# Two-fold symmetric split of the 1024-point token transform, with earlier weight loads and moved store waits

## The edit

The sequence table of 1024 by 512 cosines and sines is replaced by four tables of 256 input rows. DVE folds the input of the transform twice, in place, while the even projections still run (`fold`): token t with 1024 - t, then t with 512 - t, which leaves four sets of 256 inputs, for even and odd outputs of cosine and sine, and one left-over input (token 256) that enters as a product with a single row. The channel product is then taken of the folded tokens, with only the cosine or only the sine table. DVE merges the four results with stride 2. Apart from that, the modulation weights are issued in setup, the first tile's square and root are done in modulation, and the wait for the last stores of the output projection is taken by SP, ACT and POOL in the routing stage, where the buffers are used again.

```diff
 class Setup(Stage):
...
     def sync(self, sp):
         m, io = self.m, self.m.io
-        sp.dma_start(m.st[:, 0:KT], io["c"].rearrange("o (p k) -> (o p) k", k=KT)).then_inc(self.loaded, 16)
-        sp.dma_start(m.st[:, KT:2 * KT], io["c_ctx"].rearrange("(p k) -> p k", k=KT)).then_inc(self.loaded, 16)
+        sp.dma_start(m.kv[:, 0:KT], io["c"].rearrange("o (p k) -> (o p) k", k=KT)).then_inc(self.loaded, 16)
+        sp.dma_start(m.kv[:, KT:2 * KT], io["c_ctx"].rearrange("(p k) -> p k", k=KT)).then_inc(self.loaded, 16)
+        self.modulation.load_weights(sp)
...
+    def load_weights(self, sp):
+
+        w = self.m.io["ada_w"][self.layer].rearrange("(p k) n -> p k n", k=KT)
+        for k in range(KT):
+            sp.dma_start(self.chunk(k), w[:, k, 0:self.COLS]).then_inc(self.pair[k // 2], 16)
+
     def sync(self, sp):
         m, io, L = self.m, self.m.io, self.layer
-        w = io["ada_w"][L].rearrange("(p k) n -> p k n", k=KT)
-        for k in range(KT):
-            sp.dma_start(self.chunk(k), w[:, k, 0:self.COLS]).then_inc(self.pair[k // 2], 16)
...
 
     def act(self, act):
         m, L = self.m, self.layer
+        self.norm.square(act, 0)
+        self.norm.root(act, 0)
         act.wait_ge(self.ready, 1)
...
+        self.norm.variance(dve, 0)
         dve.wait_ge(self.spread, 2)
         v.tensor_copy(m.bc[:, D:2 * D], m.ps[:, BANK:3 * BANK])
+        self.norm.inverse(dve, 0)
...
         for t in range(NT + 2):
-            if t < NT:
-                x = m.st[:, (t % 2) * D:(t % 2 + 1) * D]
+            if self.first <= t < NT:
                 if self.layer:
                     act.wait_ge(self.x_new, t + 1)
-                else:
-                    act.wait_ge(self.xl[t % 2], 16 * (t // 2 + 1))
-                act.drain()
-                a.activation(m.mx[:, LT * QW:LT * QW + D], x, ACT.Square, accum_out=m.ss[:, t:t + 1]).then_inc(self.squared, 1)
-                act.wait_ge(self.varied, t + 1)
-                a.activation(m.rstd[:, t:t + 1], m.rstd[:, t:t + 1], ACT.Sqrt).then_inc(self.rooted, 1)
+                self.square(act, t)
+                self.root(act, t)
...
         dve.wait_ge(self.done, 12)
         bias = m.st[:, 0:512].rearrange("p (g n) -> p g n", g=4)
         for t in range(NT):
+            if t % 3 == 0:
+                dve.wait_ge(self.done, 14 + t)
+                self.fourier.fold(dve, t // 3)
             tmp = m.st[:, 512 + (t % 2) * 512:1024 + (t % 2) * 512].rearrange("p (g n) -> p g n", g=4)
...
+    SEQ_AT, CHANNEL_AT = 18432, 18432 + 1536
+    E_AT, O_AT, EVEN_AT, END_AT, ENDS_AT, END_ROW_AT = 1536, 2049, 2570, 3090, 3100, 3360
...
     def sync(self, sp):
-        m, io = self.m, self.m.io
-        w = m.w
-        sp.dma_start(w[:, 256:256 + LT * 1024], io["dft_seq"]).then_inc(self.tables, 16)
         self.out.load_weights(sp)
 
-    CHANNEL_AT, MID_AT, SMALL_AT = 18432, 18688, 18704
-
     def load_tables(self, sp):
 
-        w, io = self.m.w, self.m.io
-        sp.dma_start(w[:, self.CHANNEL_AT:self.CHANNEL_AT + 256], io["dft_channel"]).then_inc(self.channel_in, 16)
-        sp.dma_start(w[:, self.MID_AT:self.MID_AT + LT], io["dft_mid"]).then_inc(self.channel_in, 16)
-        sp.dma_start(w[:, self.SMALL_AT:self.SMALL_AT + CT * 512], io["dft_ctx"]).then_inc(self.channel_in, 16)
+        m, io, row = self.m, self.m.io, self.ENDS_AT
+        sp.dma_start(m.w[:, self.CHANNEL_AT:self.CHANNEL_AT + 256], io["dft_channel"]).then_inc(self.channel_in, 16)
+        sp.dma_start(m.w[:, self.SEQ_AT:self.SEQ_AT + 1536], io["dft_seq"]).then_inc(self.channel_in, 16)
+        sp.dma_start(m.bc[:, self.EVEN_AT:self.EVEN_AT + 2 * 257], io["dft_even"]).then_inc(self.channel_in, 16)
+        sp.dma_start(m.bc[0:1, row:row + 257], io["dft_end"]).then_inc(self.channel_in, 16)
+        sp.dma_start(m.gt[:, D:2 * D], io["dft_ctx"]).then_inc(self.channel_in, 16)
+
+    def fold(self, dve, g):
+
+        v, bc, H, Q = self.nc.vector, self.m.bc, self.H, self.Q
+        f = self.m.mx[:, (4 + g) * TOK:(4 + g) * TOK + SEQ]
+        e, o = bc[:, self.E_AT:self.E_AT + H + 1], bc[:, self.O_AT:self.O_AT + H]
+        v.tensor_tensor(e[:, 1:H], f[:, 1:H], f[:, SEQ - 1:H:-1], ALU.add)
+        v.tensor_tensor(o[:, 1:H], f[:, 1:H], f[:, SEQ - 1:H:-1], ALU.subtract)
+        v.tensor_copy(e[:, 0:H + 1:H], f[:, 0:H + 1:H])
+        dve.drain()
+        v.tensor_tensor(f[:, 0:Q], e[:, 0:Q], e[:, H:Q:-1], ALU.add)
+        v.tensor_tensor(f[:, Q:2 * Q], e[:, 0:Q], e[:, H:Q:-1], ALU.subtract)
+        v.tensor_tensor(f[:, 2 * Q + 1:3 * Q], o[:, 1:Q], o[:, H - 1:Q:-1], ALU.subtract)
+        v.tensor_tensor(f[:, 3 * Q + 1:SEQ], o[:, 1:Q], o[:, H - 1:Q:-1], ALU.add)
+        v.tensor_copy(f[:, 3 * Q:3 * Q + 1], o[:, Q:Q + 1])
+        v.tensor_copy(bc[:, self.END_AT + g:self.END_AT + g + 1], e[:, Q:Q + 1])
+
+    def quarter(self, j):
+
+        return self.m.ht[:, j * 512:(j + 1) * 512]
 
     def spectrum(self, t):
 
         return self.m.ht[:, t * 1024:(t + 1) * 1024]
 
+    def end_row(self):
+        return self.m.bc[0:1, self.END_ROW_AT:self.END_ROW_AT + 512]
+
+    def ctx_bank(self, t):
+        return 6 if t == LT else 4
+
     def pe(self, pe):
-        m, te = self.m, self.nc.tensor
-        pe.wait_ge(self.channel_in, 48)
-        for t in range(NT):
-            if t >= 2:
-                pe.wait_ge(self.spread_a, t - 1)
-                pe.wait_ge(self.spread_d, t - 1)
-            b = 2 * (t % 2) * BANK
+        m, te, Q = self.m, self.nc.tensor, self.Q
+        pe.wait_ge(self.channel_in, 80)
+        channel = m.w[:, self.CHANNEL_AT:self.CHANNEL_AT + 256]
+        for g in range(4):
+            last = te.matmul(m.bank(4)[0:1, g * P:(g + 1) * P], m.bc[:, self.END_AT + g:self.END_AT + g + 1], channel[:, 0:P],
+                             start=True, stop=True)
+        last.then_inc(self.channel, 1)
+        for j in range(8):
+            if j >= 4 and j % 2 == 0:
+                pe.wait_ge(self.spread_a, j // 2)
+            if j >= 4 and j % 2 == 1:
+                pe.wait_ge(self.spread_d, j // 2 - 1)
+            for g in range(4):
+                at = (4 + g) * TOK + j * P
+                last = te.matmul(m.bank(j % 4)[:, g * P:(g + 1) * P], m.mx[:, at:at + P],
+                                 channel[:, j // 4 * P:(j // 4 + 1) * P], start=True, stop=True)
+            last.then_inc(self.channel, 1)
+        for t in range(LT, NT):
+            if t == LT + 1:
+                pe.wait_ge(self.spread_a, 1)
+            b = self.ctx_bank(t) * BANK
             for g in range(4):
                 last = te.matmul(m.ps[:, b + g * 256:b + (g + 1) * 256],
-                                 m.mx[:, (4 + g) * TOK + t * P:(4 + g) * TOK + (t + 1) * P], m.w[:, self.CHANNEL_AT:self.CHANNEL_AT + 256],
+                                 m.mx[:, (4 + g) * TOK + t * P:(4 + g) * TOK + (t + 1) * P], channel,
                                  start=True, stop=True)
             last.then_inc(self.channel, 1)
-        pe.wait_ge(self.spread_a, NT)
-        pe.wait_ge(self.spread_d, NT)
-        pe.wait_ge(self.tables, 16)
-        seq = m.w[:, 256:256 + LT * 1024].rearrange("p (t s n) -> p t s n", t=LT, s=2)
+        pe.wait_ge(self.spread_a, 5)
+        pe.wait_ge(self.spread_d, 4)
+        tab = lambda i: m.w[:, self.SEQ_AT + i * Q:self.SEQ_AT + (i + 1) * Q]
+        even = lambda j: m.bc[:, self.EVEN_AT + j * (Q + 1):self.EVEN_AT + (j + 1) * (Q + 1)]
         for g in range(4):
-            b = 3 * (g % 2)
+            b, c = 3 * (g % 2), slice(g * P, (g + 1) * P)
+            if g == 1:
+                pe.wait_ge(self.spread_a, 7)
+                pe.wait_ge(self.spread_d, 6)
             if g >= 2:
                 pe.wait_ge(self.folded, g - 1)
-            for t in range(LT):
-                last = te.matmul(m.bank(b + 1), self.spectrum(t)[:, g * 256 + P:(g + 1) * 256], seq[:, t, 1, :],
-                                 start=(t == 0), stop=(t == LT - 1))
+            for odd in range(2):
+                for j in range(2):
+                    last = te.matmul(m.bank(b + 1)[:, odd * Q:(odd + 1) * Q], self.quarter(4 + 2 * odd + j)[:, c],
+                                     tab(2 + 2 * odd + j), start=(j == 0), stop=(j == 1))
             last.then_inc(self.sine, 1)
-            for t in range(LT):
-                te.matmul(m.bank(b), self.spectrum(t)[:, g * 256:g * 256 + P], seq[:, t, 0, :],
-                          start=(t == 0), stop=(t == LT - 1))
-            for t in range(LT):
-                last = te.matmul(m.bank(b + 2, 1), self.spectrum(t)[:, g * 256:g * 256 + P],
-                                 m.w[:, self.MID_AT + t:self.MID_AT + t + 1], start=(t == 0), stop=(t == LT - 1))
+            for j in range(2):
+                te.matmul(m.bank(b, Q + 1), self.quarter(j)[:, c], even(j), start=(j == 0), stop=False)
+            te.matmul(m.bank(b, Q + 1), self.end_row()[:, c], m.bc[0:1, self.ENDS_AT:self.ENDS_AT + Q + 1],
```

(112 more changed lines are left out.)

## What the kernel has to compute

```python
def modulation(cond, w, b):
    m = jax.nn.silu(cond) @ w + b
    return jnp.split(m[..., None, :], MOD_CHUNKS, axis=-1)

def fourier_mix(f):                       # f: (1, 1024, 512) latent, (1, 256, 512) context
    b, L, _ = f.shape
    fg = f.astype(jnp.float32).reshape(b, L, FOURIER_GROUPS, FOURIER_GROUP_W)
    y = jnp.fft.fft2(fg, axes=(1, 3), norm="ortho").real
    return y.astype(f.dtype).reshape(b, L, D_FOURIER)

def even_mixer(h, w_in, w_s, b_s, w_out):
    u, v, f = jnp.split(h @ w_in, [D_GMLP, 2 * D_GMLP], axis=-1)
    mixed = jnp.concatenate([gmlp_spatial_gating(u, v, w_s, b_s), fourier_mix(f)], axis=-1)
    return mixed @ w_out
```

## Baseline

| | |
|---|---|
| time, median of 3 | 3054.61 us (3051.25 to 3058.05) |
| the profiled execution | 3052.33 us, span 3050.6 us |
| PE busy | 2820.5 us, 92% of the span |
| DVE, ACT, POOL busy | 1122.2, 1187.8, 981.3 us |
| granted PE clock, mean | 0.965 of full speed |
| moved by DMA | 709.59 MB, mean 233 GB/s |

### Its profile

The page is one execution under the profiler, slowest core; times in us unless marked ns, Lnnn a source line. Parts: engine busy times, 40 slices in busy tenths (PEclk is TensorE's granted clock), DMA queues, the critical chain, the costliest instruction groups (busy, mean ns, idle before and its releaser), DMA issues.

```text
span 3050.6 us, 44421 instructions
## 1 busy us (share of the span) xinstructions
PE 2820.5 (92%) x12351; PEld 1223.7 (40%) x12352; DVE 1122.2 (37%) x1822; ACT 1187.8 (39%) x1333; POOL 981.3 (32%) x953
## 2 busy tenths in 40 slices
PE   4999999898999999999949998889899999999994
PEld 1455544443333333333315544445433333333331
DVE  2313125523333333333326723745513333333333
ACT  1210112213555555555522003742125555555550
POOL 1100010065455555445520000100165555545452
PEclk7999999899999999999979999999899999999997
DMA  8430266437988889999667102023178899999995
GB/s 337 180 154 1 114 232 236 169 126 270 364 291 295 285 290 322 376 374 327 171 187 268 39 0 59 1 72 140 47 275 298 295 366 351 374 380 363 365 324 188
DMA packets 154378, 709.59 MB, mean 233 GB/s; under 512 B 38498, under 2 KB 39806, under 8 KB 97980
## 3 DMA queue, kind: packets, MB, share of 16 engines
q1 hardware_dynamic: 93540, 541.53, 45.3%
q0 software_dynamic: 58160, 157.64, 19.6%
q10 hardware_dynamic: 2600, 9.45, 0.8%
HBM read 622.55 MB, written 121.51 MB: 244 GB/s over the span
## 4 chain that ended last, share of the span: by engine, by line
PE 80%; DMA 10%; ACT 3%; DVE 3%; issue 3%; DVEq 1%; POOLq 1%; ACTq 0%; SPq 0%; POOL 0%
PE ps L2014 41%; PE ps L1083 7%; PE ps L1145 5%; PE ps L567 5%; PE ps L638 5%; PE ps L1817 4%; DMA y<-gt,kv 3%; DMA y<-st,kv 3%; PE ps L1830 1%; DMA st<-x 1%; PE ps L2015 1%; PE ps L1390 1%; PE ps L867 1%; PE ps L579 1%; PE ps L760 1%
## 5 line engine op out<-in xcount | busy, mean ns | idle before, releaser
L2014 PE MATMUL ps<-arena,bc 128*64 x2224 | 984.9, 596 | 17.7 <-DVE bc L2108 10.2
L2015 PE MATMUL ps<-ht,bc 128*64 128x512 f32 x2224 | 985.0, 596 | 0.0
L1973 POOL DMA_INDIRECT bc<-h,kv x580 | 585.7, 1010 | 210.3 <-issue 178.0
L2074 ACT COPY ht<-arena 128x2048 f32 x282 | 521.8, 1897 | 155.3 <-issue 102.2
L2014 PE MATMUL ps<-arena,st 128*64 x1112 | 509.7, 602 | 23.4 <-issue 15.2
L2014 PEld LDWEIGHTS ps<-arena,bc 128*64 128x64 f32 x2224 | 295.0, 137 | 577.2 <-issue 574.6
L2015 PE MATMUL ps<-ht,st 128*64 128x512 f32 x1112 | 509.7, 602 | 0.0
L2108 DVE STREAM_TRANSPOSE bc<-bc 128x1024 f32<-128x1024 f32 x141 | 290.4, 2060 | 34.3 <-DMA bc<-h,kv 34.3
L2015 PEld LDWEIGHTS ps<-ht,bc 128*64 128x64 f32 x2224 | 295.0, 137 | 0.0
L2014 PEld LDWEIGHTS ps<-arena,st 128*64 128x64 f32 x1112 | 154.2, 139 | 343.3 <-issue 343.3
L2088 ACT COPY ht<-arena 128x2048 f32 x139 | 264.2, 1901 | 44.5 <-DMA arena<-exp_w_down 38.6
(11 more groups left out here) (262 smaller groups left out, 2976.1 us busy)
## 6 DMA issues: line engine op xcount, KB each, us to landing
arena<-exp_w_gate SPq DMA_DIRECT2D x128, 1024.0 KB, 11.1
arena<-exp_w_up SPq DMA_DIRECT2D x128, 1024.0 KB, 18.3
arena<-exp_w_down SPq DMA_DIRECT2D x128, 1024.0 KB, 19.4
arena<-ada_w POOLq DMA_DIRECT2D x40, 1024.0 KB, 7.3
xres<-st SPq DMA_DIRECT2D x28, 512.0 KB, 3.1
arena<-y SPq DMA_DIRECT2D x28, 512.0 KB, 4.7
y<-gt SPq DMA_DIRECT2D x20, 512.0 KB, 6.1
bc<-h,kv POOLq DMA_INDIRECT x580
```

Source lines behind the costliest of these rows:

```text
L1973: g.indirect_dma_start(out=self.rows(parity)[:, c * 256:(c + 1) * 256], out_offset=None, in_=h2, in_offset=bass.IndirectOffsetOnAxis(ap=m. ...
L2014: te.matmul(out[0:UNIT], lhs[:, 0:UNIT], first, start=start, stop=stop)
L2015: return te.matmul(out[UNIT:P], lhs[:, UNIT:P], second, start=start, stop=stop)
L2074: a.copy(held[:, k], ring[:, k]).then_inc(self.held_gu, 1)
```

## Measured

New time over old: 0.9817, so faster.

The changed kernel takes 2999.36 us (median of 4 runs, 2995.57 to 3001.13) where the kernel before takes 3054.68 us; the ratio is 0.9817, 95% interval 0.98 to 0.9834. That is 55 us less, where 69 were forecast. The profiled execution took 3000.92 us, its span is 2999.2 us, and its mean granted clock 0.964.

A forecast was written before the change was run, and what follows sets the result against it. PE alone was taken to bound the Fourier stage, 88 us falling to about 23.5. Savings of 64.5 + 2.5 + 2 = 69 us gave 2985.5 us; likely misses add 3 or 5 to 10 us, a lower clock would give about 3056.

The forecast's parts named there:

- likely misses: Next stage's weights landing late, plus 5 to 10 us, or folds showing at the end of the projections, plus 3 us.
- The price of a product: Fourier stage on PE: 256 columns of the context product cost 7.03 / 32 = 0.22 us, used to price the new products.
- The terms 6.5, 9 and 7: New Fourier stage: channel part 6.5 us with copies, sequence part 8 plus 1 for waits, context 7; stage about 23.5 us.
- The single row: Sequence part of the Fourier stage: counted among a group's nine products of about 256 columns, 2.0 us together.
- Folds and merges hidden: DVE's folds, about 3.4 us a group, stay hidden beside PE's projections; its merge, 1.8 us a group, overlaps PE.
- The output weights landing in time: The next stage's weights, now alone, should land within the shorter Fourier stage; landing late would add 5 to 10 us.
- The weights of modulation: Modulation weights take 19.2 us from their last issue; issued some 2.5 us earlier they bring about 2.5 us.
- The store waits: Output projections: nothing in layer 0, where a POOL store ends last; at most 3.1 us in layer 1; counted as 2.
- The fear for the clock: Expert blocks: PE keeps a lower granted clock, 3.5% of 2000 us, giving back all 69 us; nothing pointed to it.

## Afterwards

### Why the prediction was right in kind and wrong in size

The main cause of the gain of 55 us is that the Fourier stage of layer 0, in which PE alone sets the pace, fell from 88.0 to 36.3 us: 51.7 us in the profile, and 50.7 us in the times of a kernel with nothing but the fold (3002.15 against 3052.84 us, ratio 0.9827, interval 0.9811 to 0.9844). The rest, about 3 us, comes with the earlier issue of the modulation weights and the first tile's norm that was moved with it. A kernel with everything but the fold has the ratio 0.9991, and 0.9827 times 0.9991 is 0.9818, beside 0.9817 for the whole change.

The direction, the engine that bounds the stage, and what is hidden beside it were right. The size was not: 2985.5 us was forecast, with likely misses of 3 to 10 us above it, and 2999.4 came.

- **The price of a product: the step that failed.** The prediction took a row of the old profile, 7.03 us for x32 of the context product, and got 0.22 us for a product of 256 columns. The x32 counts instructions, and a float32 product is two of them. The code makes 16 such products (four groups, two tiles, cosine and sine), so one costs 0.44 us. With that price the same sum gives an estimated 10.5 us for the channel products (32 of 128 columns at 0.22 and 8 of 256 at 0.44) and 15.8 us for the 36 sequence products; measured were 11.8 and 17.1, against the forecast 6.5 and 9. The context product with the copy behind it took 7.4 us, forecast 7. The terms 6.5, 9 and 7 add up to 22.5 us, and the prediction put down 23.5. Against that the stage of 36.3 us was forecast 12.8 us too short, and that is most of the miss (69 us forecast, 55 measured). The old code's rows could have shown it: 62.2 us were there for 64 products of 512 columns and 32 of one, which no price of 0.22 us for 256 columns reaches.
- **That it is the price and not waiting** was tested: with the nine products of every group issued twice, the sequence part grew from 17.1 to 34.3 us. With 0.22 us a product 36 more would have cost 8 us. PE was busy in all of the 17.1 us before, and in all of the 34.3 us with the products doubled.
- **Why the price is so high** was tested on the context product: with bfloat16 operands it took 1.9 us in 16 instructions, in float32 6.9 us in 32. A float32 product costs 0.43 us for 256 columns, a bfloat16 one 0.11, four times less. The Trainium skill's page FP8 and Floating Point Precision, section TensorE Precision Notes, says that true FP32 makes four passes through the PE array. The runs agree, with a ratio of 0.433 to 0.109; the profile shows two instructions, each taking twice the time of a bfloat16 one, and does not show the passes themselves.
- **The single row.** The ninth product of a group, with only one input row, was priced like the others. Leaving it out saved 3.3 us over four groups, 0.82 us each, so its surplus over 0.43 us is 1.6 us of the stage. Its four products with the channel table, 1.03 us at the start of the stage, stand in no term of the prediction; they are most of what the channel part took above the 10.5 us. The left-over token costs 4.3 of the stage's 36.3 us in all. A last input that the symmetry leaves over is small in arithmetic and dear in time.
- **Folds and merges hidden: right.** DVE works 5.1 of the 17.1 us of the sequence part, and its folds in the even projections end within 0.1 us of the point at which PE ends: from the first product of that stage to the first of the next it is 148.78 us with the folds and without them.
- **The output weights landing in time: right.** The 4 MB landed 13.1 us after their issue at the start of the stage of 36.3 us, and the output projection of layer 0 lasts as long as before (206.5 and 206.6 us from the end of the Fourier stage to the first product of the routing stage).
- **The weights of modulation: the number right, the way to it in part luck.** 2.5 us were forecast from an issue 2.5 us earlier; the Fourier stage begins 2.5 us earlier in the profile of the changed kernel, and 3 us between the means of three and five profiles, which themselves lie up to 3 us apart. But the last weights were issued only 1.7 us earlier, PE took them up 1.8 us earlier (24.57 against 26.38 us), and the store of their result was issued 0.6 us earlier (31.03 against 31.63 us). In the changed kernel the chain of waits comes to that store from the load of x, for which the moved square of the first tile waits, and no longer from the weights. The rest of the gain arose behind that, where the moved norm acts too; no run tells them apart.
- **The store waits: nothing, where 2 us were forecast.** In layer 1 the prediction counted the landing of a store without asking who else was late. SP, its stores done, waited another 6.0 us for DVE at the meeting, and without the store wait it waited 8.6 us for DVE. In layer 0 it waited 2.0 us more for POOL, as forecast.
- **The fear for the clock: not borne out.** The granted clock is 1.00 all through the new stage, and its mean over the span is 0.964 beside 0.965.
- **The layer-0 experts took about 3 us longer.** They and the routing take 976.7 and 975.9 us in two profiles of the old code and 978.7 to 980.6 us in six changed kernels, the one without the fold among them. This was not foreseen, and its cause was not found; two profiles of the one kernel are too few to rule out chance.

### What to carry to other kernels

Before a row's time is divided by its count, hold the count against the loops of the code; a float32 product shows as two PE instructions here, and a price per instruction taken as one per product made the new stage look a third too short. Check such a price against a second row that is already in the profile, as the 62 us of the old sequence products would have done. To price the removal of a wait before a meeting, look at what the engine waits for after it: here SP stood 2 and 6 us at the meeting itself.

### What the runs showed of the hardware

At the full granted clock (1.00 in these stretches) a bfloat16 product of 128 rows and 256 columns came every 0.109 us, a float32 one every 0.433 us; of 512 columns a float32 one came every 0.86 us (eight in 6.87 us in the kernel before). The Trainium skill's page TensorE: Matmul & The Clock Gate, section Back-to-back issue gap, gives N / 2.4 + 2.5 ns for the gap of an isolated warm product, an estimated 109 ns for 256 columns. The bfloat16 run agrees, though it is a stream with a weight load to every product, for which the page gives other figures at 128 and 512 columns; no run here has a bfloat16 stream at these lengths.

Short float32 products stop getting cheaper. In the channel part 32 products of 128 columns took 7.34 us, 0.23 us each; in the kernel before, the one-column products took, by its chain of waits,

```profile
337.83 1.68 PE ps L767 x16
```

that is eight products in 1.68 us, 0.21 us each. One column costs about as much as 128: there is a floor near 0.21 us. In the channel part the weight loads are busy 11.0 of 11.8 us. The 0.23 us at 128 columns are still about half of the 0.43 us at 256, so by these prices a third fold, from 256 columns to 128, would still shorten the sequence products, and a fourth hardly; neither was tried.

A float32 product of one input row and 257 columns cost 0.82 us, not less than one of 128 rows but about twice as much. The Trainium skill's page TensorE: Matmul & The Clock Gate, section Why this matters for your kernels, says that a single product over 32 rows takes the same time as one over 128; no run here has 32 rows, and for one row, between products of 128, the runs measured more.
